# Layer 1 of a two-layer trunk: the prompts run ahead, and their down phase is spread over the latents' attention

### What is the reference?

```
def trunk(x, cond, W, rope_e, rope_o, cache):
    for l in range(DEPTH):
        sh1, sc1, g1, sh2, sc2, g2 = modulation(cond, W['w_mod'][l], W['b_mod'][l])
        h = rmsnorm(x, W['g_mix_norm'][l]) * (1 + sc1) + sh1
        ...
            q, k, v = jnp.split(h @ w_in, SPLIT_O, axis=-1)      # 16 query heads, 2 kv heads of 64
            if ctx is None:                                      # prompts: 2 x 256 tokens, dense
                o = dense_attention_blocked(q, k, v, HEAD_DIM ** -0.5, sink=sk)
            else:                                                # latents: window of +-128 keys and 512 context keys
                o = window_attention_with_context(rope(q), rope(k), v, ctx[0], ctx[1], HEAD_DIM ** -0.5, sk)
            o = o @ w_out
        x = x + g1 * o
        h = rmsnorm(x, W['g_ffn_norm'][l]) * (1 + sc2) + sh2
        x = x + g2 * conv_ffn(h, ...)
    return rmsnorm(x, W['g_final']), states

def conv_ffn(h, w_up, conv_w, conv_b, w_down):                   # 1024 -> 2 x 2816 -> 1024
    gate, val = jnp.split(h @ w_up, 2, axis=-1)
    gate = gp[:, :-2] * conv_w[0] + gp[:, 1:-1] * conv_w[1] + gp[:, 2:] * conv_w[2] + conv_b
    return (jax.nn.silu(gate) * val) @ w_down
```

### Which lines change?

The prompts of layer 1 now go through attention and output projection before the latents' input projection. Their norm for the FFN is applied in parts between the latents' projection tiles, and their up phase (all 22 blocks of `w_up`) runs by itself ahead of the latents' attention. The prompts' down phase, 8 blocks of 22 products, is spread over the 16 latent attention units, 11 products a unit, with its residual adds, squares and sums at fixed tiles; it keeps bank 6, its norm sums bank 7, so the latents' accumulators no longer alternate and use banks 4 and 5 alone. In this attention ScalarE empties one accumulator instead of VectorE, and VectorE's reciprocal replaces ScalarE's Ln and Exp. The latents then have an output projection, an up phase and a down phase of their own, so `w_up` and `w_down` of layer 1 are read twice. `w_down` goes through its two buffers; the eight resident ones are gone.

```
-        def pair_attention(units, recip_act, mods=(), lag=2):
+        def pair_attention(units, recip_act, mods=(), lag=2, fill=None):
...
-                un["acc"] = [hold(4 + 2 * (u % 2) + half, readers=2, told=False) for half in range(2)]
+                un["acc"] = [hold((4 if un.get("one") else 4 + 2 * (u % 2)) + half, readers=2, told=False) for half in range(2)]
...
                     ins.then_inc(h.full, 1)
+                    if fill is not None:
+                        fill[0](t)
                     if t >= lag:
                         pv(t - lag)
...
+                def evacuate(u):
+                    a1, w = units[u]["acc"][1], units[u]["w"]
+                    A.wait_ge(hp_pv.sem, base_pv + units[u]["t0"] + len(units[u]["tiles"]))
+                    if u >= 2:
+                        A.wait_ge(hp_fin.sem, base_fin + u - 1)
+                    s1 = units[u]["sink"][1]
+                    A.copy(ot[u % 2][64:128, 0:w], banks[a1.b][64:128, 0:w]).then_inc(a1.empty, 1)
+                    A.activation(rt[u % 2][64:128, 0:w], banks[a1.b][0:64, 0:w], AF.Identity, bias=esink[0:64, s1:s1 + 1]).then_inc(a1.empty, 1)
...
+                    if fill is not None and u >= 1 and ti == 2:
+                        evacuate(u - 1)
...
+                        if fill is not None and u >= 1 and ti == 3:
+                            recip(u - 1)
...
-        def ffn_up(l, units, first, mods_at={}, resident=None):
+        def ffn_up(l, units, first, actT, q0, mods_at={}):
...
-        def ffn_down(l, acted, chunks, lag=1, resident=None, after=None):
+        def ffn_down(l, acted, chunks, q0, lag=1):
...
+            dwork = [(m, ch, hold(ring(5))) for m in range(8) for ch in chunks]
...
+        pair_attention(units, True)
+        mem.free("QcP", "KcP", "VcP")
...
+        project_out(wouto, ld_wouto, [(hp_fin.sem, hp_fin.n)],
+                    [dict(x=NP2.x, n=TP, cond=0, norm=NP2, OT=lambda kc: OTp[:, kc, :])], 1)
...
+                if 6 <= i < 14:
+                    norm_part_act(NP2, i - 6, 1, 1, 0, h2p)
...
+                if 4 <= i < 12:
+                    norm_part_dve(NP2, i - 4)
...
+        acted, up1 = ffn_up(1, units, NJ, actP, NJ)
+        p_acted = max(acted(jj, 0) for jj in range(NJ))
+        G.wait_ge(up1.full, up1.at)
+        for q in range(4):
+            up_load(2 * NJ + q)
...
+        NP3 = Norm(lambda c: xTp[:, c, :], TP, bank=7, own=rsp)
+        NP3.add_parts(range(8))
+        hdn = [hold(6) for m in range(8)]
+        SHARE = [0, 0, 5, 1, 1, 1, 1, 1, 1]
+
+        def down_pe(m, jj):
+            q, h = 8 + m, hdn[m]
+            if jj == 0:
+                if m == 0:
+                    T.wait_ge(ff_act.sem, p_acted)
+                T.wait_ge(ld_dn[q % 2].sem, 16 * (q // 2 + 1))
+                room(h)
+            ins = T.matmul(banks[h.b], wdn[q % 2][:, jj, :], actP[:, jj, :], start=(jj == 0), stop=(jj == NJ - 1))
+            if jj == NJ - 1:
+                ins.then_inc(h.full, 1)
...
+        def fill_pe(t):
+            u, ti = divmod(t, 9)
+            at = 11 * u + sum(SHARE[:ti])
+            for i in range(at, at + SHARE[ti]):
+                down_pe(i // NJ, i % NJ)
+            if u >= 2 and u % 2 == 0 and ti == 6:
+                sum_part(NP3, u // 2 - 1)
...
+        for m in range(8):
+            G.wait_ge(hdn[m].full, hdn[m].at)
+            dn_load(10 + m)
+        pair_attention(units, False, fill=(fill_pe, fill_act, fill_dve))
...
+        out1 = project_out(wouto, ld_wouto, [(hp_fin.sem, hp_fin.n)], c2, 1)
...
-        mem.free("wdn0", "wdn1", "rsp")
-        resident = [mem.alloc("wdx%d" % m, [NJ, 128], BF16) for m in range(8)]
-        acted, up1 = ffn_up(1, units, 4, resident=resident)
-        ffn_down(1, acted, chunks, resident=resident, after=(9, lambda: final(NP3, (o_yp, xTp, 0))))
+        final(NP3, (o_yp, xTp, 0))
+        actS = mem.alloc("actS", [NJ, 512], BF16)
+        NS3 = Norm(lambda c: xTs[:, c, OWNOFF:OWNOFF + 512], 512, bank=6)
+        units = [dict(h=h2s, ready=lambda kc: (n_msk.sem, 4), g=(0, 258), v=(1, 257), segs=1, off=0),
+                 dict(h=h2s, ready=lambda kc: (n_msk.sem, 4), g=(256, TQ1), v=(257, 513), segs=1, off=256)]
+        acted, _ = ffn_up(1, units, 4, actS, 2 * NJ)
+        ffn_down(1, acted, [dict(x=NS3.x, n=512, cond=1, norm=NS3, act=actS, off=0, units=[0, 1])], 16)
```

More of the change, by code:

```diff
@@ L443, in norm_sums, with norm_part_dve, norm_part_act @@
             norm_rstd(N)
+        def norm_part_dve(N, c):
+            g = N.out0 + c
+            if g >= 3:
+                V.wait_ge(n_out.sem, g - 2)
+            V.tensor_tensor(tm[g % 3][:, 0:N.n], N.x(c), N.rs[:, 0:N.n], ALU.mult).then_inc(n_mul.sem, n_mul.one())
+        def norm_part_act(N, c, l, k, j, dst):
+            g = N.out0 + c
+            A.wait_ge(n_mul.sem, g + 1)
+            A.activation(dst[:, c, :], tm[g % 3][:, 0:N.n], AF.Identity, bias=mod_sh(l, k, c, j),
+                         scale=gm[l][k][:, c, j:j + 1]).then_inc(n_out.sem, n_out.one())
         def norm_apply(N, l, k, j, dst):
-            n = N.n
             V.wait_ge(n_rs.sem, N.ready)
@@ L450, in norm_apply @@
             for c in range(8):
[L451 to L457, removed]
+                norm_part_dve(N, c)
+                norm_part_act(N, c, l, k, j, dst)
             N.mul_done = n_mul.n
@@ L729, in build_program @@
         mem.free("hTp", "cqp", "ckvp", "kpep")
-        def pair_attention(units, recip_act, mods=(), lag=2):
+        def pair_attention(units, recip_act, mods=(), lag=2, fill=None):
             pt = [mem.alloc("pt%d" % i, [2, units[0]["w"]], BF16) for i in range(6)]
-            ot = [mem.alloc("ot%d" % i, [512], F32) for i in range(2)]
-            rt = [mem.alloc("rt%d" % i, [512], F32) for i in range(2)]
+            ot = [mem.alloc("ot%d" % i, [units[0]["w"]], F32) for i in range(2)]
+            rt = [mem.alloc("rt%d" % i, [units[0]["w"]], F32) for i in range(2)]
             base_pv, base_fin, base_rl = hp_pv.n, hp_fin.n, hp_rl.n
@@ L821, in at_scalar @@
                         pend.append((u, t + lag + 2))
+                    if fill is not None:
+                        fill[1](t)
+                if fill is not None:
+                    evacuate(len(units) - 1)
                 for u, t in pend:
@@ L829, in scale_out, with recip @@
                     w = un["w"]
-                    V.wait_ge(hp_rl.sem, base_rl + u + 1)
-                    V.tensor_tensor(un["out"], ot[u % 2][:, 0:w], rt[u % 2][:, 0:w], ALU.mult).then_inc(hp_fin.sem, hp_fin.one())
+                    e = G if un.get("pool") else V
+                    e.wait_ge(hp_rl.sem, base_rl + u + 1)
+                    e.tensor_tensor(un["out"], ot[u % 2][:, 0:w], rt[u % 2][:, 0:w], ALU.mult).then_inc(hp_fin.sem, hp_fin.one())
+                def recip(u):
+                    r_ = rt[u % 2]
+                    w = units[u]["w"]
+                    a1 = units[u]["acc"][1]
+                    V.wait_ge(a1.empty, a1.done)
+                    V.reciprocal(r_[:, 0:w], r_[:, 0:w]).then_inc(hp_rl.sem, hp_rl.one())
+                    scale_out(u)
                 for u, un in enumerate(units):
@@ L864, in at_vector @@
                             scale_out(u - 1)
-                    else:
-                        V.reciprocal(r_[:, 0:w], r_[:, 0:w]).then_inc(hp_rl.sem, hp_rl.one())
-                        scale_out(u)
+                    elif fill is None:
+                        recip(u)
                 if recip_act:
                     scale_out(len(units) - 1)
+                elif fill is not None:
+                    recip(len(units) - 1)
             at_tensor()
@@ L1462, in up_pool @@
                         G.wait_ge(work[i][1].full, work[i][1].at)
-                        up_load(l * NJ + k)
-                        if resident is not None and 6 <= k < 14:
-                            G.dma_start(out=resident[k - 6][:], in_=d_wdn[l, k - 6]).then_inc(ld_dx[k - 6].sem, ld_dx[k - 6].dma())
+                        up_load(q0 + k)
                     else:
@@ L1471, in up_tensor @@
                 for i, (jj, u) in enumerate(seq):
-                    U, (hg, hv), q = units[u], work[i], l * NJ + jj
+                    U, (hg, hv), q = units[u], work[i], q0 + jj
                     T.wait_ge(ld_up[q % 4].sem, 16 * (q // 4 + 1))
@@ L1539, in ffn_up @@
             return (lambda jj, u: base + pos[(jj, u)] + 1), work[-1][1]
-        def ffn_down(l, acted, chunks, lag=1, resident=None, after=None):
[L1543 to L1546, removed]
-            def dn_mm(i, m, ch, h):
[L1549 to L1555, removed]
+        def ffn_down(l, acted, chunks, q0, lag=1):
+            dwork = [(m, ch, hold(ring(5))) for m in range(8) for ch in chunks]
+            def dn_mm(i, m, ch, h):
+                q = q0 + m
+                w = wdn[q % 2]
+                T.wait_ge(ld_dn[q % 2].sem, 16 * (q // 2 + 1))
                 for jj in range(NJ):
@@ L1564, in dn_pool @@
```

(123 more changed lines are left out.)

26 lines of the change are left out of this document (17 added, 9 removed).

### What did one profiled run look like?

One profiled execution on the slowest core, in us unless ns is written; L12 is line 12 of the kernel. 1 busy time (PEld: TensorE's weight loads), 2 busy tenths in 40 slices (PEclk: granted clock), 3 DMA queues, 4 the chain that ended last, 5 costly groups with the idle time before them and its releaser, 6 DMA issues.

```text
span 1460.3 us, 24783 instructions; the slowest of 8 cores (1451.3 to 1460.3 us)
## 1 busy us (share of the span) xinstructions
PE 1258.8 (86%) x7479; PEld 619.1 (42%) x7479; DVE 704.1 (48%) x1257; ACT 796.9 (55%) x1308; POOL 80.1 (5%) x145
## 2 busy tenths in 40 slices
PE   2755777669999899799999999988699898999996
PEld 1323343222222333345555555545233255666542
DVE  0435575455332233357666631157755547666432
ACT  2534565558999899765333321174767647444211
POOL 1040010000000000010111000000000000110000
PEclk7865898779999999989999999999655598999998
DMA  9995330405000000094988453550000001994002
GB/s 184 213 167 99 88 45 1 158 30 94 1 1 1 1 1 1 1 154 71 149 141 143 78 92 61 98 102 1 1 1 2 1 1 25 166 159 72 1 30 87
DMA packets 27722, 99.37 MB, mean 68 GB/s; under 512 B 4624, under 2 KB 8112, under 8 KB 26064
## 3 DMA queue, kind: packets, MB, share of 16 engines
q0 software_dynamic: 19568, 74.76, 31.4%
q1 hardware_dynamic: 8032, 23.02, 5.1%
HBM read 165.37 MB, written 5.83 MB: 117 GB/s over the span
## 4 chain that ended last, share of the span: by engine, by line
PE 76%; DVE 7%; DMA 7%; issue 6%; ACT 2%; POOL 1%; DVEq 0%; SPq 0%; ACTq 0%; POOLq 0%
PE ps L1479 24%; PE ps L779 14%; PE ps L791 12%; PE ps L1559 12%; PE ps L971 4%; PE ps L1057 3%; DMA wkv<-w_kv 3%; DMA xTs<-xc 2%; PE ps L423 1%; PE ps L1659 1%; PE ps L1298 1%; DMA wm<-w_mod 1%; POOL sqw L535 1%; DVE ot L854 1%; PE ps L1028 1%
## 5 line engine op out<-in xcount | busy, mean ns | idle before, releaser
L817 ACT ACTIVATE pt<-ps 128x772 bf16<-128x772 f32 (+7 forms) x496 | 353.1, 742 | 80.3 <-PE ps L791 71.0
L1479 PE MATMUL ps<-h2s,wup 128*128 128x387 bf16 (+3 forms) x1408 | 200.4, 300 | 0.0
L1494 ACT ACTIVATE ct<-ps,consts 128x512 f32<-128x512 f32 (+2 forms) x132 | 88.6, 673 | 188.5 <-PE ps L1479 165.6
L1479 PE MATMUL ps<-h2p,wup 128*128 128x512 bf16 x704 | 164.4, 387 | 7.3 <-DMA wup<-w_up_r 2.7
L1479 PEld LDWEIGHTS ps<-h2s,wup 128*128 128x128 bf16 x1408 | 135.5, 97 | 59.3
L1519 DVE SCALAR_TENSOR_TENSOR ct<-ps,consts,ct 128x510 f32<-128x510 f32 (+3 forms) x132 | 81.4, 617 | 102.9 <-ACT ct L1494 101.4
L850 DVE COPY rt<-ps 64x386 f32<-64x386 f32 (+1 forms) x24 | 14.5, 606 | 199.1 <-PE ps L779 199.0
L1479 PEld LDWEIGHTS ps<-h2p,wup 128*128 128x128 bf16 x704 | 69.1, 99 | 89.1 <-issue 16.4
L1559 PE MATMUL ps<-actT,wdn 128*128 128x386 bf16 (+1 forms) x528 | 99.2, 343 | 0.0
L1522 DVE SCALAR_TENSOR_TENSOR ct<-ps,consts,ct 128x510 f32<-128x510 f32 (+3 forms) x132 | 81.5, 617 | 14.5 <-DVE ct L1519 0.9
L791 PE MATMUL ps<-QbT,KbT 96*128 96x386 bf16 x320 | 77.9, 324 | 11.9 <-issue 4.8
(11 more groups left out here) (222 smaller groups left out, 1677.8 us busy)
## 6 DMA issues: line engine op xcount, KB each, us to landing
wup<-w_up_r POOLq DMA_DIRECT2D x44, 512.0 KB, 7.2
wmx<-w_mod POOLq DMA_DIRECT2D x24, 512.0 KB, 6.9
wm<-w_mod POOLq DMA_DIRECT2D x19, 512.0 KB, 7.9
wdn<-w_down_r POOLq DMA_DIRECT2D x8, 704.0 KB, 7.5
wdx<-w_down_r POOLq DMA_DIRECT2D x8, 704.0 KB, 18.1
woute<-w_out_e POOLq DMA_DIRECT2D x2, 2048.0 KB, 20.0
xc<-xc SPq DMA_DIRECT2D x2, 2048.0 KB, 8.8
xTs<-xc SPq DMA_DIRECT2D x2, 1544.0 KB, 26.3
```

What stands on the lines that cost most here:

```text
L817: A.activation(pt[t % 6][:nk, :, a:b], ps[:nk, h.b:h.b + 2, a:b], AF.Exp, scale=un["scale"]).then_inc(h.empty, 1)
L1479: ins = T.matmul(banks[h.b][:, 0:c1 - c0], wup[q % 4][:, kc, w0:w0 + 128], U["h"][:, kc, c0:c1], start=(kc == 0), stop=(kc == 7))
L1494: A.activation(ct[i % 4][:, 0:v1 - v0], banks[hg.b][:, s_:s_ + v1 - v0], AF.Identity, bias=cb[:, jj:jj + 1], scale=cw[:, jj, 1:2]).then_in ...
```

### How fast was the old version?

| | |
|---|---|
| time, median of 3 executions | 1462.11 us (1458.96 to 1471.76) |
| profiled execution, its own time | 1461.46 us |
| its span on the slowest core | 1460.3 us |
| TensorE busy | 1258.8 us (86%) |
| ScalarE busy | 796.9 us (55%) |
| VectorE busy | 704.1 us (48%) |
| GpSimd busy | 80.1 us (5%) |
| read from HBM | 165.37 MB |

### Did it help?

Slower: a run takes 1.0% more time than it did.

The changed kernel takes 1479.45 us (median), against 1462.87 us for the kernel before on the same chips: a ratio of 1.010, 95% interval 1.0078 to 1.0123. It is slower by about 15 us. (In some executions the cores of one die run at a lower clock; they are left out of the ratio.)

A forecast was written before the change was run, and what follows sets the result against it. TensorE at its slow clock was taken to pace the latents' attention, with waits the change fills; -18 -33 +5 +11 +4, about -31 us, gave 1431 us, 8 times in 10 between 1408 and 1457.

The forecast's parts named there:

- -18 (attention): Latents' attention in layer 1, filled with down products: 112 us instead of about 130, 18 less.
- -33 (down phase): Down phase, 81 us before, keeps half its products; bound by weight blocks landing: about 48 us, 33 less.
- +5 (up phase): Up phase split in two passes, each reading 512 KB blocks near what the queue carries: 5 us more.
- +11 (second projection and norms): Second entry into an output projection at slow clock, and latents' norms no longer hidden behind prompt products: 11 us more.
- +4 (norm parts): Norm parts between the rotary tiles on VectorE: 4 us more.
- waits on the attention's accumulators: Latents' attention: waits on the single pair of accumulators, 12 us, included in the 112 us expected.
- the clock would hold: Latents' attention behind the dense up phase: filled waits keep the clock from falling to 0.50, which would mean about 190 us.
- the same products were to need half their time: Latents' attention: at full clock TensorE's attention products need half their slow-clock time, some 60 us.
- where I had 100: TensorE's work in the filled latents' attention: some 60 us for attention plus 40 us for 176 down products.

### Why was the prediction wrong?

The forecast was 1431 us; the kernel took 1479. The sum was -18 (attention) -33 (down phase) +5 (up phase) +11 (second projection and norms) +4 (norm parts) = -31 us. The median core's layer 1 changed by +10 us. Of the 41 us between, 31 lie in the latents' attention and 11 in the prompts' attention, which the sum left out; the other terms nearly cancel.

**The main cause: a wait that the fill itself brought in.** The prompts' down products have one PSUM bank. The first product of each new block waits until VectorE has added the block before it into the residual, up to 1.7 us in seven units, 11.3 us in all. With the products alternating between two banks (and the norm's sums moved behind the attention) the kernel took 1466.2 us, 1.0011 times the kernel before, instead of 1.010 times, and its attention 128.0 us instead of 138.7. That is the whole slowdown. I had allowed 12 us for waits on the attention's accumulators and had not counted this bank at all. It explains why the kernel got slower, not why it did not get 31 us faster.

**The term that was mis-sized: the attention, 112 us expected, 139 measured, where it had taken 127.5 (first score to last value product).** That the clock would hold was right: 0.96 to 1.00 with the fill, and 0.50 with the fill taken out behind the same dense up phase. Two steps failed in this term: the wait on the fill's own bank was put at nothing (11.3 us, above), and at full clock the same products were to need half their time, about 60 us for the attention. The traces say otherwise. These are consecutive TensorE instructions (start, us, line, what), first of the kernel before at 0.50, then of the changed kernel at 1.00 (xN: N products in a row; QcS,KcX are scores of a context tile, QcS,KcS of a window tile, pt,VcX value products):

```profile
1157.43 0.40 PE L791 MATMUL ps<-QcS,KcX 64*128 64x257 bf16 x2
...
1157.76 0.61 PE L779 MATMUL ps<-pt,VcX 128*128 128x257 bf16 x2
...
1158.30 0.31 PE L791 MATMUL ps<-QcS,KcS 64*110 64x73 bf16 x2
...
1158.54 0.61 PE L779 MATMUL ps<-pt,VcX 128*128 128x257 bf16 x2
```

```profile
1230.99 0.28 PE L800 MATMUL ps<-QcS,KcX 64*128 64x257 bf16 x2
...
1231.21 0.39 PE L1873 MATMUL ps<-actP,wdn 128*128 128x512 bf16 x1
...
1231.43 0.39 PE L788 MATMUL ps<-pt,VcX 128*128 128x257 bf16 x2
...
1231.75 0.13 PEld L800 LDWEIGHTS ps<-QcS,KcS 64*110 64x110 bf16 x2 [0.21 <-issue]
1231.75 0.26 PE L800 MATMUL ps<-QcS,KcS 64*110 64x110 bf16 x2
```

The starts, not the durations, tell how long TensorE's queue was held. A context tile's score pair plus its two value products occupied TensorE's queue 0.33 + 0.54 us at 0.50, and 0.22 + 0.32 us at 1.00: 0.61 of the time, not half. What hardly shrinks is a fixed part around each score pair (two 64-row products side by side). Beyond its columns, worked out at 1.2 and 2.4 GHz, a pair took 0.12 us at the slow and 0.11 us at the full clock in a context tile, 0.18 and 0.14 us in a window tile, for every width from 73 to 257 columns; the passage from value products back to scores took another 0.11 and 0.10. At full clock that is 33 us in 144 tiles, beside 37 us of attention columns and 38 us of down columns: 108 us, where I had 100. The trace has TensorE busy for more, 116.5 of 138.9 us on core 3 and 118.9 of 141.3 us on core 4 (granted clock 0.99 and 0.96), so 8 to 11 us of busy time stay outside this count. The 22 us left are waits: 11.3 us for the fill's bank, 8.2 us in 16 waits for an exponential to empty a score bank (3.5 us of it at the stage's start), and 2.5 us for which the profile names nothing. So the 27 us over the forecast are 11 us of the fill's bank, 8 us of products that take more than half, and about 8 us outside the count.

The fixed part goes with the weight loads of the score pairs, as these rows show (changed kernel, then the kernel before; mean ns behind the comma):

```profile
L800 PEld LDWEIGHTS ps<-QcS,KcS 64*110 64x110 bf16 x160 | 10.1, 123 | 14.6 <-issue 13.4
L800 PEld LDWEIGHTS ps<-QcS,KcX 64*128 64x128 bf16 x128 | 7.0, 93 | 23.5 <-issue 23.5
```

```profile
L791 PEld LDWEIGHTS ps<-QcS,KcS 64*110 64x110 bf16 x154 | 13.5, 163 | 31.0 <-issue 30.2
...
L791 PEld LDWEIGHTS ps<-QcS,KcX 64*128 64x128 bf16 x122 | 7.0, 101 | 21.6 <-issue 21.6
```

In all four cases the fixed part of a pair is its load plus 0.015 to 0.02 us, and the passage back is about the 0.10 to 0.11 us that a value product's load takes. This reads as one load left uncovered at each change between 64-row and full-array products, twice a tile; it is a reading of times, not shown by a run: taking tiles in pairs halved the passages and left the time at 1.0077 times the kernel before. The Trainium skill, in "TensorE: Matmul & The Clock Gate", section "The mechanism", says that weight loads overlap running products only where the row groups differ and that tiles in different row groups start about 4 ns apart. The second half agrees: the two 64-row score products of a tile start 3 to 6 ns apart. The first does not hold as it stands: between full-array products, which all use the same rows, a load begins about 0.01 us after the start of the product ahead of it, and down products of 512 columns follow one another in 0.215 us, their columns alone being 0.213.

**Single accumulators.** The latents' value products had one pair of PSUM banks left instead of two, and I had put the waits on it at 12 us. Without the fill they were that large: one pair gave units of 8.8 us and two pairs 8.0 us, 12 us over the attention, at the slow clock. In the filled kernel five down products stand ahead of the first value product of a unit, and the wait on this eviction is in none of its rows. So the 12 us stood for a wait that did not come, and other waits of 11 us took its place: that this part of the sum fits is luck.

**The term that was missing: the prompts' attention, +11 us.** The sum took it as unchanged. It took 36.2 us where the kernel before spent 25.1 before the latents' scores began. VectorE sets it: from 987 to 1020 us it is busy 26.7 us, TensorE 18.5, ScalarE 23.6, and its five operations in a unit take 3.6 us (0.76 + 0.68 + 0.69 + 0.74 + 0.69). Before, its backlog was worked off under the latents' attention; now the output projection waits for the last unit. With one of the five, the final multiplication, given to GpSimd the stage fell to 32.5 us.

**What was right.** The down phase: -33 expected, -30 measured in the products (78.8 to 48.6 us, where 48 had been forecast) and -29 with the end of the kernel. Its weight blocks bound it as forecast: 22 products took 4.9 us, then TensorE mostly waited 1.3 to 2.0 us for the 704 KB block. In these rows the block issued at 1426.14 us, when the products ahead had freed its buffer, lets its own products start at 1434.67, 8.5 us later:

```profile
1426.14 0.53 POOL L1443 DMA_DIRECT2D wdn<-w_down_r  x1 [4.22 <-PE ps L1594]
...
1427.58 4.91 PE L1594 MATMUL ps<-actS,wdn 128*128 128x512 bf16 x22 [1.77 <-DMA wdn<-w_down_r]
...
1434.67 4.91 PE L1594 MATMUL ps<-actS,wdn 128*128 128x512 bf16 x22 [1.97 <-DMA wdn<-w_down_r]
```

The second output projection with the norms out in the open: +11 expected, +10 measured (the gap ahead of the latents' up phase went from 5 us, ahead of the joint one, to 11.5 us). The latents' input projection with the prompts' norm parts between its rotary tiles: +4 expected, +4 measured. No run takes these two stages apart, so only their sizes are confirmed. The up phase: +5 expected, -2 measured; with TensorE busy 75.0 of 75 us and DMA at 0.81 in the prompts' pass, reading `w_up` twice cost no time, only 35 MB of traffic together with `w_down`.

Together: the fill did absorb a down phase of about 50 us (with the down products as a stage of their own the kernel took 1520 us), but doing the prompts separately costs about 25 us of its own, and the filled attention is 13 us longer than the one it replaces.

### What carries over to other kernels?

Where fill work accumulates in one PSUM bank, give it a second one (worth 13 us here); putting its emptying ahead of the other work in the emptying engine's order might serve as well, which no run here tried. TensorE takes its products in order, so a wait of the fill stalls the main work too. When a stage runs at the slow clock, do not halve its time for the fast one; take start-to-start times of the same products from a stretch at full clock, as the fixed part at each change between 64-row and full-array products hardly shrinks (0.23 against 0.21 us in a context tile here). And when a stage is moved away from the one behind it, look for the backlog of the engine that bounded it, which used to be hidden.

### What did the runs show of the hardware?

The granted clock followed the fill: with 11 products of 512 columns in each unit it stood at 0.96 to 1.00, and without them at 0.50 for 120 us, although TensorE showed 99.6 us of busy time in those 120. The Trainium skill ("TensorE: Matmul & The Clock Gate", section "What's actually happening") names two levels of this clock, half and full rate. In layer 1 all traces agree, with means between them only where a stretch spans a change. In layer 0 of the changed kernel's profiled execution they do not: cores 4 and 5 stood at 0.81 in stretches between 164 and 325 us, and fell 8 to 9 us behind the others.

The width of a score pair counts at both clocks. From its start to the next product a window tile's pair, where nothing delayed it, took 0.24 us at 73 columns, 0.33 at 183 and 0.39 at 257 at 1.2 GHz, and 0.17, 0.22 and 0.25 us at 2.4 GHz. A context tile's pair, whose weights are 128 columns wide instead of 110, took 0.33 and 0.22 us at 257 columns, less than the window tile's: at 2.4 GHz its weight load takes 93 ns, the narrower one 123.
